# Norms in pieces, ada by layer, x and identity loaded first, both halves of the recurrence alternating, probabilities released bank by bank

### What does this kernel compute?

```python
for l in range(2):
    m = silu(cvec) @ w_ada[l] + b_ada[l]          # six sections of 1024: sh1, sc1, g1, sh2, sc2, g2
    h = rmsnorm(x, norm1_g[l]) * (1 + sc1) + sh1
    u = h @ w_in[l]                               # columns for four mixers
    mix = concat(mla(u), hgrn(u), fourier(u), windowed_attention(u)) @ w_out[l]
    x = x + g1 * mix
    h = rmsnorm(x, norm2_g[l]) * (1 + sc2) + sh2
    x = x + g2 * (routed_experts(h) + shared_expert(h))   # 64 experts, top 6, router h @ w_router
y = rmsnorm(x, final_norm_g)
```

### What does the change do?

- **Ada by layer.** `unit_at` is `l * N_LAYER + n`: each layer's stream has eight ada units first, then w_in, sixteen ada units (pieces 1 and 2 of that layer), w_out and the experts. 24 units move from layer 0 to layer 1. In the mixers of each layer piece 1 stands where piece 2 of layer 0 stood, and piece 2's two sections stand ahead of and behind the mean of the recurrence's outputs. In layer 1 piece 0 is multiplied ahead of the sums of squares.
- **Start.** Of the constants only the identity and ones (256 columns) are loaded ahead of x; the rest follows the first ada piece. POOL's eleven remaining layer loads wait in layer 0 for the eighth ada unit; the three caches have their own semaphore and are transposed with the vectors.
- **Norms.** xn comes in four pieces of two blocks, each followed by its modulation. The squares are taken by ACT (`squared`); the waits for cache and vectors move to ACT's `take_vectors`, in layer 1 at the end of the layer before.
- **Router.** The router's weights are the stationary side, 64 wide, and h streams 256 columns; Exp is taken on the transposed result, and two transposes bring it back.
- **Recurrence.** `within()` goes once through both halves, alternating r by product, into four banks, and stands before `transpose_probs(1)`.
- **Probabilities.** `p_turned` and `p_copied` count banks; `values` waits for each head's bank. The second values go to bank 5.

```diff
@@ units, SP
-    if l == 0:
-        return n
-    return N_LAYER + (l - 1) * (N_LAYER - NSP * PAIR) + n - (PAIR if n < U_ADA2 else NSP * PAIR)
+    return l * N_LAYER + n
...
-            sp.dma_start(cst[:], a["consts"]).then_inc(glob_in, 16)
+            sp.dma_start(cst[:, 0:CONST_HEAD], a["consts"][:, 0:CONST_HEAD]).then_inc(glob_in, 16)
...
+                ada(U_ADA1, 0)
                 if l == 0:
-                    ada(U_ADA1, 0)
+                    sp.dma_start(cst[:, CONST_HEAD:], a["consts"][:, CONST_HEAD:]).then_inc(consts_in, 16)
                 for j, (c0, w) in enumerate(IN_UNITS):
                     load(l, U_IN + j, both(w_in_v[l, :, :, :, c0:c0 + w], w))
-                if l == 0:
-                    for k in range(1, NSP):
-                        ada(U_ADA2 + (k - 1) * PAIR, k)
+                for k in (1, 2):
+                    ada(U_ADA2 + (k - 1) * PAIR, k)
@@ POOL
+                if l == 0:
+                    pool.wait_ge(slot_full[(PAIR - 1) % RING], 32)
@@ PE, start of a layer
+                c.then_inc(S["cache_turned"][0], 1)
+                if l > 0:
+                    for q in range(2):
+                        ada_section(0, q, 6)
...
                 for j in range(KB // 2):
                     wait(pe, "squares", l, j + 1)
                     sum_squares(5, j)
                 if l == 0:
                     for q in range(2):
                         ada_section(0, q, 6)
-                    ada_turn(0, 7)
-                pe.wait_ge(layer_in, (l + 1) * 16 * LOADS)
...
+                ada_turn(0, 7)
+                wait(pe, "moe_added", l, 0)
@@ PE, probabilities
                             m = tr(ps[:, (6, 7, 0, 2, 3, 4)[3 * n + i // 4], (i % 4) * T:(i % 4 + 1) * T], src)
-                    m.then_inc(S["p_turned"][0], 1)
+                            if i % 4 == 3:
+                                m.then_inc(S["p_turned"][0], 1)
...
                     for h in range(4):
+                        wait(pe, "p_copied", l, 3 * n + (3 * h + 2) // 4 + 1)
@@ PE, ada piece 1 and the recurrence
-                if l == 0:
-                    wait(pe, "qrot_used", l, 1)
-                    for q in range(2):
-                        ada_section(2, q, 6)
-                    pe.wait_ge(rows_copied, 3)
+                wait(pe, "qrot_used", l, 1)
+                for q in range(2):
+                    ada_section(1, q, 6)
+                pe.wait_ge(rows_copied, 3 * l + 2)
                 transpose_probs(0)
...
-                def within(r):
-                    for n in range(8):
-                        for j in range(NCK):
-
-                            w = (j + 1) * CK if j < 2 else P
-                            m = mm(ps[0:w, 6 - 2 * r + n // 4, (n % 4) * T + j * CK:(n % 4) * T + (j + 1) * CK],
+                def within():
+                    for n, j, r in product(range(8), range(NCK), range(2)):
+
+                        w = (j + 1) * CK if j < 2 else P
+                        m = mm(ps[0:w, (6 + n // 4, n // 4)[r], (n % 4) * T + j * CK:(n % 4) * T + (j + 1) * CK],
...
-                within(0)
...
+                pe.wait_ge(mod_taken, 3 * l + 2)
+                wait(pe, "pv_copied", l, 1)
+                within()
                 transpose_probs(1)
-                values(1, lambda h, c: vM[:, (1, 2, 0)[c], h * MV:(h + 1) * MV])
...
+                wait(pe, "p_copied", l, 4)
                 for n in range(4):
                     m = tr(ps[:, 2, n * P:(n + 1) * P], KD[:, n, :])
                 m.then_inc(S["kd_turned"][0], 1)
-                within(1)
+                values(1, lambda h, c: vM[:, (1, 2, 0)[c], h * MV:(h + 1) * MV])
@@ PE, router
-                for g in range(NG):
-                    for b in range(KB):
-                        wait(pe, "h_ready" if g == 0 else "h_ready_lat", l, KB + b + 1)
-                        m = mm(ps[:, 6, g * NE:(g + 1) * NE], hT[:, b, g * T:(g + 1) * T], wr[:, b, :],
-                               start=(b == 0), stop=(b == KB - 1))
+                for b in range(KB):
+                    wait(pe, "h_ready", l, KB + b + 1)
+                    wait(pe, "h_ready_lat", l, KB + b + 1)
+                    m = mm(ps[0:NE, 6, 0:TT], wr[:, b, :], hT[:, b, :], start=(b == 0), stop=(b == KB - 1))
...
+                        if g == 0 and b == 2:
+                            wait(pe, "route_exp", l, 1)
+                            for i in range(NG):
+                                m = tr(ps[:, 7, i * NE:(i + 1) * NE], rgT[0:NE, i, :], NE)
+                            m.then_inc(S["route_turned"][0], 1)
@@ ACT
+                for j in range(N_OUT):
+                    wait(act, "mix_added", l, j + 1)
+                    squared(j).then_inc(S["squares2"][0], 1)
...
+                if l + 1 < DEPTH:
+                    take_vectors(l + 1)
+                for j in range(KB // 2):
+                    wait(act, "moe_added", l, j + 1)
+                    squared(j).then_inc(S["squares"][0], 1)
@@ DVE
-                    sig(v.tensor_tensor(xn, xT[:], rstd[:].unsqueeze(1).broadcast_to([P, KB, TT]), ALU.mult), "xn_ready")
-                    wait(dve, "xn_ready", l, k + 1)
                     for b in range(KB):
+                        if b % 2 == 0:
+                            c, j = slice(b, b + 2), k * KB // 2 + b // 2 + 1
+                            sig(v.tensor_tensor(xn[:, c], xT[:, c], rstd[:].unsqueeze(1).broadcast_to([P, 2, TT]), ALU.mult), "xn_ready")
+                            wait(dve, "xn_ready", l, j)
```

More of the change, by code:

```diff
@@ L159, in constant_array @@
     add("ident", np.eye(P))
+    add("ones", np.ones((P, P)))
     add("flip", np.eye(P)[::-1])
@@ L216 @@
 CONST_W = sum(w for _, w in CONSTS.values())
+CONST_HEAD = 2 * P
 def build(nc, a, out):
@@ L321, in build @@
         F2 = pT[:, 8:12, :].rearrange("p (b g) t -> p b (g t)", b=2)
-        modrows = [pT[:, 8:12, :].rearrange("p c t -> p (c t)")] * 2 + [U[:, U_Q + k % 2, :] for k in range(NSP - 2)]
+        modrows = [pT[:, 8:12, :].rearrange("p c t -> p (c t)"), U[:, U_Q, :], U[:, U_KV, :]]
         mixers.close()
@@ L875, in transpose_probs @@
                         wait(pe, "kvout_copied", l, 1)
-                    wait(pe, "p_copied", l, n)
                     for h in range(4):
@@ L974, in _ @@
                 m.then_inc(S["st_done"][0], 1)
-                if l == 0:
-                    wait(pe, "pv_copied", l, 2)
-                    for q in range(2):
-                        ada_section(4, q, 1)
-                    pe.wait_ge(mod_taken, 4)
-                    pe.wait_ge(rows_copied, 5)
                 wait(pe, "at_masked", l, 1)
-                wait(pe, "pv_copied", l, 2)
                 wait(pe, "st_copied", l, 1)
@@ L1285, in copy, with take_vectors, squared, ada_copy @@
                     return c
-                wait(act, "vec_turned", l, 1)
-                copy(lvec[:, 0:R_QN].rearrange("p (r b) -> p r b", b=BL), ps[:, 0, 0:R_QN].rearrange("p (b r) -> p r b", b=BL))
-                copy(lvec[:, R_QN:], ps[:, 0, R_QN:VROWS], "vec_stored")
+                def take_vectors(l):
+                    wait(act, "cache_turned", l, 1)
+                    copy(lvec[:, 0:R_QN].rearrange("p (r b) -> p r b", b=BL), ps[:, 4, 0:R_QN].rearrange("p (b r) -> p r b", b=BL))
+                    copy(lvec[:, R_QN:], ps[:, 4, R_QN:VROWS], "vec_stored")
+                    copy(kcT[:], ps[:, 4, P:2 * P])
+                    copy(ckvT[:, 2, :], ps[:, 4, 2 * P:3 * P])
+                    copy(krT[NOPE:, 2, :], ps[NOPE:NOPE + ROPE, 4, 3 * P:4 * P], "cache_copied")
+                def squared(j):
+                    nb = slice(2 * j, 2 * j + 2)
+                    return fn(xn[:, nb], xT[:, nb], ACT.Square)
+                def ada_copy(k, bank):
+                    unit_done(act, l, (U_ADA1 if k == 0 else U_ADA2 + (k - 1) * PAIR) + PAIR - 1)
+                    fn(modrows[k], B(bank), ACT.Copy).then_inc(rows_copied, 1)
+                def ada_take(k, bank):
+                    act.wait_ge(rows_turned, 3 * l + k + 1)
+                    rows = B(bank).rearrange("p (i c r) -> p i c r", i=4, c=SECT)
+                    fn(modT[:, 3 * l + k].rearrange("p q h c g -> p (q h) c g"), rows[:, :, :, 0:NG], ACT.Copy).then_inc(mod_taken, 1)
+                if l > 0:
+                    ada_copy(0, 6)
+                if l == 0:
+                    take_vectors(0)
                 wait(act, "mean_done", l, 1)
@@ L1911, in _ @@
                                                          mod[:, 5, b, g:g + 1], xT[:, b, t], ALU.mult, ALU.add)
[L1912 to L1917 removed]
+                    sig(ins, "moe_added")
+                wait(dve, "moe_added", l, KB // 2)
             assert chain.k == chain.n, ("DVE_LINKS", chain.k)
```

201 lines of the change are left out of this document (78 added, 123 removed).

### Where does the old version spend its time?

How to read it: one execution, slowest core, us unless ns; L and a number is a source line. 1 busy time by engine, 2 the same in 40 slices (tenths; PEclk the granted TensorE clock), 3 DMA queues, 4 the chain that set the end, 5 groups by cost and what they waited for, 6 DMA issues and landing times.

```text
span 1565.9 us, 19555 instructions
## 1 busy us (share of the span) xinstructions
PE 1245.8 (80%) x7623; PEld 748.7 (48%) x7623; DVE 380.9 (24%) x760; ACT 316.1 (20%) x523; POOL 37.9 (2%) x71
## 2 busy tenths in 40 slices
PE   4899898787887778876858969978787877878575
PEld 2686668634433324343336848864343333434233
DVE  1114311522312222221221152253221221222123
ACT  1133320311211111110111251131111111211012
POOL 3000000200000000000000001000000000000000
PEclk8899789789989899898978986979999989989897
DMA  9847688499999999999992400239999999999992
GB/s 347 256 146 264 262 344 337 167 392 380 409 394 376 409 409 408 396 409 385 405 353 89 153 33 3 89 152 394 392 409 388 404 407 409 409 396 409 408 407 83
DMA packets 152334, 496.54 MB, mean 317 GB/s; under 512 B 16030, under 2 KB 36618, under 8 KB 151856
## 3 DMA queue, kind: packets, MB, share of 16 engines
q1 hardware_dynamic: 149712, 490.39, 81.1%
q0 software_dynamic: 2528, 4.88, 1.0%
HBM read 493.46 MB, written 1.74 MB: 316 GB/s over the span
## 4 chain that ended last, share of the span: by engine, by line
PE 51%; DMA 32%; SPq 8%; DVE 4%; ACT 3%; issue 2%; POOL 0%; DVEq 0%; POOLq 0%
DMA ring<-in_moe_w_up 21%; PE ps L1186 13%; DMA ring<-in_moe_w_down 8%; SPq L503 7%; PE ps L1219 7%; PE ps L757 5%; PE ps L1002 4%; PE ps L1074 3%; PE ps L942 3%; PE ps L764 3%; PE ps L709 2%; PE ps L1085 2%; PE ps L654 2%; DMA ring<-in_w_ada 1%; PE ps L1045 1%
## 5 line engine op out<-in xcount | busy, mean ns | idle before, releaser
L1186 PE MATMUL ps<-ring,hslots 128*32 128x512 f32 (+2 forms) x2048 | 381.9, 728 | 177.9 <-DMA ring<-in_moe_w_up 176.0
L1186 PEld LDWEIGHTS ps<-ring,hslots 128*32 128x32 f32 (+2 forms) x2048 | 113.1, 141 | 436.6 <-issue 433.6
L1219 PE MATMUL ps<-ring,hidT 128*32 128x512 f32 (+2 forms) x1024 | 168.2, 629 | 30.8 <-DMA ring<-in_moe_w_down 29.8
L1871 DVE TENSOR_TENSOR hid<-ps,silu_g 128x256 f32<-128x256 f32 x48 | 30.1, 627 | 516.8 <-ACT silu_g L1475 516.8
L1475 ACT ACTIVATE silu_g<-ps 128x256 f32<-128x256 f32 x48 | 18.4, 384 | 549.4 <-PE ps L1186 526.1
L1492 ACT ACTIVATE y_hi<-ps,gslot 128x512 fp32r<-128x512 f32 x88 | 102.2, 1162 | 122.5 <-PE ps L1219 122.5
L1902 DVE SCALAR_TENSOR_TENSOR y_lo<-ps,gslot,y_hi 128x512 fp32r<-128x512 f32 x88 | 97.4, 1110 | 113.8 <-ACT y_hi L1492 113.8
L1219 PEld LDWEIGHTS ps<-ring,hidT 128*32 128x32 f32 (+2 forms) x1024 | 50.3, 125 | 116.7 <-issue 110.7
L1074 PE MATMUL ps<-sel,h_hi 128*128 128x256 f32 x352 | 98.6, 312 | 1.2 <-DVE sel L1808 1.2
L1085 PE MATMUL ps<-slotT,y_hi 128*128 128x256 f32 x352 | 89.0, 291 | 2.0 <-DVE y_lo L1902 2.0
L1074 PE MATMUL ps<-sel,h_lo 128*128 128x256 f32 x352 | 89.6, 287 | 0.0
(11 more groups left out here) (325 smaller groups left out, 1166.4 us busy)
## 6 DMA issues: line engine op xcount, KB each, us to landing
ring<-in_moe_w_gate SPq DMA_DIRECT2D x256, 512.0 KB, 9.1
ring<-in_moe_w_up SPq DMA_DIRECT2D x256, 512.0 KB, 10.6
ring<-in_moe_w_down SPq DMA_DIRECT2D x256, 512.0 KB, 8.8
ring<-in_w_ada SPq DMA_DIRECT2D x96, 512.0 KB, 10.1
ring<-in_w_in SPq DMA_DIRECT2D x36, 512.0 KB, 7.6
ring<-in_w_out SPq DMA_DIRECT2D x16, 512.0 KB, 8.4
shw<-in_sh_w_gate SPq DMA_DIRECT2D x2, 1024.0 KB, 7.6
shw<-in_sh_w_up SPq DMA_DIRECT2D x2, 1024.0 KB, 9.7
```

What stands on the lines that cost most here:

```text
L1186: m = mm(ps[s * e:s * e + s, 5, :], hslots[:, buf, 4 * h + b, at + s * e:at + s * e + s], w[:, :, b, :], start=(h == 0 and b == 0), stop=( ...
L1219: m = mm(ps[s * e:s * e + s, 6 + c, :], hidT[:, f, s * e:s * e + s], w[:, f, c * 512:(c + 1) * 512], start=(f == 0), stop=(f == 1))
```

### What were the times without the change?

| | us |
|---|---|
| median of 3 runs (lowest, highest) | 1569.24 (1562.07, 1571.85) |
| the profiled execution's own time | 1567.68 |
| its span | 1565.9 |
| PE busy | 1245.8 (80%) |
| DVE, ACT busy | 380.9, 316.1 |
| DMA | 496.5 MB, mean 317 GB/s |
| mean granted TensorE clock | 0.883 of 2.4 GHz |

### What did the forecast say?

DMA was taken to bound the expert stretches, and PE's in-order work the mixers between them. Terms sum to -64.5 us, giving 1503.2 for the profiled execution and 1504 as median, range 1486 to 1526.

### What happened to the run time?

Faster: a run takes 4.7% less time than it did.

| | before | after |
|---|---|---|
| median | 1570.55 us (1562.07 to 1572.88, 4 runs) | 1494.70 us (1493.59 to 1497.66, 4 runs) |
| ratio | | 0.9534, 95% interval [0.9494, 0.9574] |
| profiled execution | 1567.68 us, span 1565.9 | 1497.66 us, span 1495.9 |

The prediction was 1504 us, range 1486 to 1526. The profiled executions differ by 70.0 us where the sum of the terms gave 64.5, so the total was a good forecast; its terms were less good, and part of them cancelled, which is luck: the mixers won 10.3 us more than forecast, and the last expert stretch gave 5.3 back.

A forecast was written before the change was run, and what follows sets the result against it.

The forecast's parts named there:

- Start, 11.0: Kernel start: fewer bytes ahead of the ada units, then waiting for w_in; -11.0 us, bounds -8 and -14.
- Ada piece 1, +2.7: Mixers: two sections fill PE's wait for the probabilities, but transposing then waits for ScalarE's ada-row copy; +2.7 us.
- Recurrence, -11.6: Mixers, each layer: 128 products alternating between row halves take 9.5 us instead of 21.1; -11.6 us.
- rival 1: Recurrence: alternating gains nothing, as changes of width or loads holding both halves cost 21.1 us again; 1527 us, chance 0.08.
- Ada piece 2, +6.6: Mixers: two sections take 8.8 us, 2.2 of it where PE waits for the squared outputs; +6.6 us.
- Mixers as a whole: Both layers' mixers, built from layer 1's 79.8 us, come to 76.0 each: -41.3 us in layer 0, -3.8 in layer 1.
- rival 2: Alternating products keep the clock at 2.4 GHz, later work runs warm, start reaches its bound; 1488 us, chance 0.14.
- Second norm and router, -3.3 each: Both layers: xn in pieces and 16 router products instead of 32, each 0.22 us whatever its columns; -3.3 us each.
- Start of layer 1, +1.0: Eight ada units must land first, one per 2.56 us; pieces win back nearly that; +1.0 us, bounds -2 and +5.
- End, -1.8: Kernel end: squares on ScalarE beside VectorE's additions, so the last comes some 1.9 us earlier; -1.8 us.
- Rival 3: Layer 1's 24 ada units are not hidden and their transfers stand in PE's path; 1600 us at 4 us each, chance 0.02.
- Rival 4: Half of layer 0's gain is lost to new waits: rows copied late, w_out late, cold sections; 1524 us, chance 0.08.

The follow-up runs named there:

- experiment 10: Changed kernel with the old order of first loads: all constants ahead of x, GpSimd's layer loads not held back; 1498.37 us.
- experiment 8: Changed kernel with layer 1's two ada pieces loading everything but doing one eighth of the products; median 1497.2 us, ratio 0.9537.
- experiment 4: Changed kernel with the probabilities' banks released all at once again, after all twelve transposes and all three copies; 1500.57 us.
- experiment 1: Changed kernel with the 128 recurrence products in the old order, 64 on one row half, then 64 on the other; 1520.55 us.
- experiment 7: Changed kernel with all six ada pieces computed in layer 0 again and none in layer 1; 1521.08 us, ratio 0.967.
- experiment 5: Changed kernel with the normalised x written by one whole instruction instead of four pieces; 1503.79 us.
- experiment 11: Changed kernel with recurrence products alternating and sorted by width, and ada rows copied between the second and third exp of the decays; 1479.81 us.
- experiments 9 and 12: Changed kernel with w_in ahead of the constants' rest and GpSimd's loads, 1494.91 us; the same plus width-sorted recurrence and early ada-row copy, 1482.06 us.

### Why was the prediction right, point by point?

- **Bound and order of stages: right.** DMA bounds the expert stretches (496.9 and 503.45 us, 0.98 and more of the DMA time), and what was won ahead of them came through, give or take their scatter.
- **Sums.** 1503.2 and 1.6 make 1504.8, which I put down as 1504. And w_in landing at 37 to 41 bounds the start at -8 and -12, where I wrote -14.
- **Start, 11.0: right, 10.0 measured, its make-up half.** PE waited for w_in as forecast, landing at 39.07 (37 to 41). The step "at 376 GB/s that is 7.0 us" for the last ada unit measured 7.8 (38.21 to 30.42), and 8.2 undone in experiment 10.
- **Ada piece 1, +2.7: right to the decimal.** The transposes come 32.0 us into the mixers; in layer 1 of before it was 29.3. That this is a wait and not work is what experiment 8 adds.
- **Bank by bank, -3.1: right** (1.76 and 1.67, experiment 4).
- **Recurrence, -11.6: mechanism right, size off.** "I take 9.5, near the scores" measured 11.3 and 11.4, so -9.8: the scores' 0.067 us a pair came true in the stretch at 0.89, but the clock was at 0.50 for most of the time (0.088). The bound below, 8.6, was wrong as a bound: sorted, the same products take 5.4 and 6.1. I had treated the change of width as part of rival 1 only, and so never priced it within the forecast. Rival 1 (1527) is refuted by experiment 1.
- **Ada piece 2, +6.6: right**, 6.1 by experiment 7 against the changed kernel. Its sections ran warm, 7.7 us for both and not 8.8.
- **Mixers as a whole: too cautious by 5.1 and 5.2 us, in spite of the recurrence's 1.8.** The step that failed is "I build both from layer 1's 79.8 us", with the low clock that this stretch had. Behind the recurrence, without piece 2's 7.7 us, the stretch took 11.0 us after; before, the same work took 18.9 (79.8 less 29.3, 10.5 and 21.1). Some 1.5 of that is the banks and 2.2 PE's wait for the squared outputs; the other 4 go with the clock, at 1.00 from 899 on. This is much of the second half of rival 2 ("transposes, values and sections after them run warm, 4 us a layer"), though the transposes still ran at 0.50, and its first half, that the products keep the clock, did not come. The clock comes back about as late after the last recurrence product as before (4.6 us against 5.3 in layer 1), and it did so without the alternation (3.0, experiment 1) and with one eighth of the sections (4.3, experiment 8). What I had left out is that both halves now stand in one stretch: transposes and values, which before lay between the two calls, now stand behind the last product and take the 5 us at 0.50, and state products, masked products and sections come after it. This is read from the positions; no run parts the calls again, so it is not tested.
- **Second norm and router, -3.3 each and -1.0 more in layer 0: 4.0 and 1.3 from the end of the projection to the gather.** So it was nearly right in layer 0 and 2 us off in layer 1. The failed term is "each instruction costs 0.22 whatever its columns", read from products of 64 columns: 0.31 and 0.41. The term for the pieces, 1.6, is right (experiment 5).
- **Start of layer 1, +1.0: right, +1.2**; the eight units streamed at the forecast pace and the last was used at 755.99, 20.3 us behind the last down weights. Against a kernel without them it is 10.5 us longer (experiment 7); that kernel in turn is 9.3 us shorter here than the kernel before, and this, the cache copies and the squares off the path and the norm in pieces, paid for the stream.
- **End, -1.8: right, -2.2.** VectorE's sixteen additions run through in 4.23 us with ScalarE's squares beside them; the table load now ends last, and PE is done 0.1 us before it:

```profile
1472.37 4.23 DVE L1901 SCALAR_TENSOR_TENSOR xT<-ps,mod,xT 128x128 f32<-128x128 f32 x16
...
1474.22 4.23 PE L1233 MATMUL ps<-HX,cst 128*128 128x256 f32 x16 [0.70 <-ACT HX L1285]
...
1477.28 1.28 ACT L1490 ACT_TABLE_LOAD   x1
1478.58 0.47 ACT L1490 ACTIVATE lnv<-ps,epsc 128x256 f32<-128x256 f32 x1
```

- **What was given back.** The last expert stretch took 5.3 us longer up to the additions. 2.8 of it are the last 32 down products, 6.42 us at a clock of 0.56 where they took 3.64 at 1.00. The other 2.5, like the 2.6 won in layer 0, are less than the 6.4 us by which this stretch scatters where nothing in it was edited.
- **Rival 3** is refuted (no wait on in_w_ada in layer 1's mixers), but experiment 7 shows its mechanism at work in the other arrangement, at 2.56 us a unit. **Rival 4** did not come: the waits in its place sum to 4.5 us in layer 0's mixers (3.39, 0.49, 0.59), and of these the 3.39 for the copied rows had stood there before as 3.49.

### What carries over to other kernels?

Small matrix products on half of the array's rows gained here by alternating between the halves and by being sorted by the width of their weights; the two gains add (23.5 to 5.8 us for 128 pairs), and both are a change of loop order. Weights that don't depend on the data belong where the transfers are idle, and this decides what shorter compute is worth: with all ada units in one layer's gaps the kernel lost 26 us, and 13.3 us of waits on DMA stood where the slow recurrence had let 4.3 through. Behind the recurrence's slow products the clock was back only after 3 to 10 us in these profiles, so it also counts what stands there, and how many such places there are. Price a wait on a small copy by what stands ahead of it on the copying engine: here 7.6 us of products cost nothing and the copy 3.4.

### What did the runs show that I had not expected?

- A pair of load and product of 32 columns costs 0.043 us when alternating and sorted at a clock of 1.00, 0.067 mixed at 0.89, 0.088 mixed at 0.50, and 0.18 with the halves apart, mostly at 0.50 (23.5 / 128).
- The clock's return at the start is not tied to PE's start alone: 42.3 and 44 us with PE starting at 39.1 (changed kernel, experiment 11), 42.8 and 38.9 with PE starting at 36.6 and 36.0 (experiments 9 and 12). The earlier start won 1.0 us in one profile and 3.3 in the other.
- In layer 1 the kernel before had two spells at the low clock around the recurrence, and the changed kernel one of the same length (13.6 us), though it holds both halves.
- The router's product with 256 columns took 0.41 us at 0.50, the one with 64 columns 0.22 to 0.25 at the same clock.
